# Two chunk buffers in place of four in the SSD stage of a retention and Mamba-2 step

## The diff under test

`SL`, the number of chunk buffers, goes from 4 to 2. Everything that is indexed by `c % SL`, the count that `loaded` waits for, and the distance `c + SL` of the fetch follow from it: chunk c's buffer, once gated, now receives chunk c+2 and not c+4, and the phase begins with two chunks loaded instead of four. The transfers and the work on the engines are the same.

```diff
@@ -1309,7 +1309,7 @@
     NX = W // P
     with ExitStack() as ctx:
         DH = 2
-        SL = 4
+        SL = 2
         bc = sb(ctx, "s_bc", [P, SL, 2, P], F32)
         zx = sb(ctx, "s_zx", [P, SL, 2, NX, P], F32)
         cr = sb(ctx, "s_cr", [P, SL, SHG, P], F32)
```

## The program it belongs to

```python
def step(s, inp):
    qc, kc, vc, lac = inp
    cum = jnp.cumsum(lac, axis=1)
    ...
    decay = jnp.exp(jnp.where(mask, diff, -jnp.inf))
    scores = jnp.einsum('bihd,bjhd->bhij', qc, kc) * decay
    intra = jnp.einsum('bhij,bjhe->bihe', scores, vc)
    cross = jnp.einsum('bihd,bhde->bihe', qc, s) * jnp.exp(cum)[..., None]
    tail = jnp.exp(cum[:, -1:, :] - cum)
    s_new = jnp.exp(cum[:, -1, :])[..., None, None] * s + jnp.einsum('bjhd,bjh,bjhe->bhde', kc, tail, vc)
    return s_new, intra + cross
...
y = (y + xs * d_skip[:, None]).reshape(b, L, SSM_DINNER)
g = y * jax.nn.silu(z)
g = _rms(g.reshape(b, L, SSM_GROUPS, SSM_DINNER // SSM_GROUPS)).reshape(b, L, SSM_DINNER)
```

## Baseline

| | before |
|---|---|
| median of 3 runs | 2537.31 us (2534.93 to 2539.39) |
| profiled execution, its own time | 2532.14 us |
| span of the profile | 2530.4 us |
| mean granted TensorE clock | 0.936 |
| busy over the span: TensorE, VectorE, ScalarE, GpSimd | 88%, 41%, 31%, 20% |
| stretch 1900 to 1960 us (SSD): TensorE, VectorE busy of 60 us | 47.72, 51.15 us |
| the same stretch: granted TensorE clock, DMA share | 0.89, 0.65 |
| first and last gate of a chunk (`s_gn`, line 1685) start at | 1887.1, 2283.9 us |

### Profiler output for the unedited kernel

The page is one execution under the profiler, slowest core; times in us unless marked ns, Lnnn a source line. Parts: engine busy times, 40 slices in busy tenths (PEclk is TensorE's granted clock), DMA queues, the critical chain, the costliest instruction groups (busy, mean ns, idle before and its releaser), DMA issues. The chain is left out here.

```text
span 2530.4 us, 46071 instructions
## 1 busy us (share of the span) xinstructions
PE 2238.6 (88%) x16118; PEld 2090.5 (83%) x16118; DVE 1028.8 (41%) x1513; ACT 781.1 (31%) x1503; POOL 504.5 (20%) x747
## 2 busy tenths in 40 slices
PE   5999999999699988996699999999927777788996
PEld 4999999999466767996599999999926666667995
DVE  4354101111244442111412255555528888883112
ACT  5111111222233332001311134433326656662002
POOL 1222000000344441000200000000016666661000
PEclk8999999999899998998799999999958888888997
DMA  5222322221767654222122222222136665664215
GB/s 194 77 79 92 112 85 86 92 96 61 199 200 213 204 173 145 80 70 100 40 86 85 93 87 85 94 94 85 70 85 157 158 159 143 148 150 130 79 60 168
DMA packets 427452, 291.87 MB, mean 115 GB/s; under 512 B 115856, under 2 KB 388880, under 8 KB 427312
## 3 DMA queue, kind: packets, MB, share of 16 engines
q1 hardware_dynamic: 379560, 262.44, 34.9%
q10 hardware_dynamic: 47808, 28.32, 3.6%
HBM read 190.50 MB, written 100.20 MB: 115 GB/s over the span
## 5 line engine op out<-in xcount | busy, mean ns | idle before, releaser
L471 PE MATMUL p1acc_ps<-xn1hi,p1whi 128*128 128x272 f32 x1536 | 256.3, 289 | 12.1 <-DVE xn1lo L170 7.8
L471 PE MATMUL p3acc_ps<-xn2hi,p3whi 128*128 128x272 f32 x1536 | 255.6, 288 | 4.1 <-DVE p3wlo L531 4.1
L471 PE MATMUL p1acc_ps<-xn1lo,p1whi 128*128 128x272 f32 x1536 | 255.6, 288 | 0.0
L471 PE MATMUL p3acc_ps<-xn2lo,p3whi 128*128 128x272 f32 x1536 | 255.5, 288 | 0.0
L471 PE MATMUL p1acc_ps<-xn1hi,p1wlo 128*128 128x272 f32 x1536 | 255.4, 288 | 0.0
L471 PE MATMUL p3acc_ps<-xn2hi,p3wlo 128*128 128x272 f32 x1536 | 255.1, 288 | 0.0
L471 PEld LDWEIGHTS p1acc_ps<-xn1hi,p1whi 128*128 128x128 f32 x1536 | 216.3, 189 | 14.0 <-issue 9.0
L471 PEld LDWEIGHTS p3acc_ps<-xn2hi,p3whi 128*128 128x128 f32 x1536 | 216.3, 189 | 4.8 <-DVE p3wlo L531 4.8
L524 DVE TENSOR_TENSOR p1wlo<-p1raw,p1whi 128x1024 fp32r<-128x1024 f32 x47 | 57.6, 1225 | 398.2 <-ACT p1whi L376 398.0
L471 PEld LDWEIGHTS p1acc_ps<-xn1lo,p1whi 128*128 128x128 f32 x1536 | 216.6, 189 | 0.0
L471 PEld LDWEIGHTS p1acc_ps<-xn1hi,p1wlo 128*128 128x128 f32 x1536 | 216.6, 189 | 0.0
(11 more groups left out here) (290 smaller groups left out, 4161.7 us busy)
## 6 DMA issues: line engine op xcount, KB each, us to landing
ret_proj<-p1res SPq DMA_DIRECT2D x48, 544.0 KB, 5.0
ssd_proj<-p3res SPq DMA_DIRECT2D x48, 544.0 KB, 2.7
p1raw<-in_ret_w_in SPq DMA_DIRECT2D x47, 512.0 KB, 4.7
p3raw<-in_ssm_w_in SPq DMA_DIRECT2D x47, 512.0 KB, 3.8
r_vg<-ret_proj SPq DMA_DIRECT2D x64, 256.0 KB, 3.5
r_sin<-in_state_ret SPq DMA_DIRECT2D x32, 512.0 KB, 5.2
out_ret_sample<-r_sout ACTq DMA_DIRECT2D x32, 512.0 KB, 4.8
s_zx<-ssd_proj SPq DMA_DIRECT2D x128, 128.0 KB, 2.3
```

The costliest lines, as they stand in the source:

```text
L471: mm = nc.tensor.matmul(acc_ps[:, s, b, 0:TB], wt[:, s, k, :], x[:, k, b * TB:(b + 1) * TB], start=(k == 0 and j == 0), stop=(k == K - 1 a ...
```

## Expected

A loop from gate through fetch to next gate was to bound the SSD stage: 11.3 us plus 0.7 for the clock, 12.0 against 5.0. 336 plus 32 less 8 gave about +360 us: 2895 us, between 2820 and 2985.

## Measured

The kernel now needs 15.7% more time.

With two chunk buffers the kernel takes 2936.66 us (2932.56 to 2940.11) against 2536.88 us: ratio 1.1575, 95% interval 1.1555 to 1.1595, some 400 us slower.

The account below looks back on a forecast made before the run.

Parts of the forecast that it names:

- the loop from one gate to the next: SSD stage: fetching chunk c+2 only after gating chunk c was to make each step 12.0 us in place of 5.0.
- two steps ahead cover nothing: SSD stage: TensorE wants chunk c+2 0.25 us after chunk c's gate starts, before its fetch could land, so none is hidden.
- The rival: SSD stage: the fetch is covered by two steps' work, 10 us against 5.8, leaving 2537 us; chance of same time 0.02.
- 1.9 us to the last issue: SSD stage, each step: from a gate's end to the issue of the last of four transfers, 1.9 us.
- 3.9 to landing: SSD stage, each step: from the issue of the last transfer until it lands, 3.9 us.
- 2.3 from the turn to the end of the intra term: SSD stage, each step: TensorE's work from turning the chunk to the intra term's end, 2.3 us.
- 2.8 for outputs and gate: SSD stage, each step: from the first output instruction to the gate's end, 2.8 us.
- 0.4 for handing over: SSD stage, each step: handing over between the parts, some 0.4 us.
- 0.7 for the lower clock: SSD stage, each step: TensorE, idle about half, works partly at clock 0.50; up to 2.3 us possible, 0.7 taken.
- the stretches around the samples: SSD stage: two already longer steps per group hide part of the fetch; 4 us a group, 32 us in all.
- the 48 gaps from chunk 1 to chunk 7: SSD stage: six steps in each of 8 groups, each 7.0 us longer, cost 336 us.
- the last fetches fall away: SSD stage: fetches no longer needed at the end take 8 us off the added time.

## Review

### Why the prediction was right, and where its sum fell short

**The main cause.** The kernel became 400 us slower because the fetch of a chunk moved into the loop from one gate to the next. A chunk's buffer is free once GpSimd has gated the chunk (multiplied its outputs by z), and a chunk is first used when TensorE turns it (transposes it). With two buffers the gate of chunk c releases the fetch of chunk c+2, and TensorE turns that chunk before it computes what the outputs of chunk c+1 need. With all four buffers kept, but each chunk fetched only two steps ahead, the kernel took 2938.83 us, as with two buffers (2936.66): it is the release, not the storage. With four buffers and a distance of three steps the loop closes over two gates, and the kernel took 2569.02 us.

**That two steps ahead cover nothing was right.** The prediction read it from the order of work: TensorE turned chunk c+2 only 0.25 us after the gate of chunk c had begun, so a fetch released by that gate had to come late by its full length. After the change TensorE waits for the data of every one of 64 chunks, 432 us in all; before, it waited for two, at the phase's start, 44 us. Of the 404 us by which the stage grew, 318 are time in which TensorE stands idle (88.5 us before, 406.8 after), and 86 are its matmuls, longer at the lower clock. The rival, that two steps of 5 us hide a fetch of 6 us, would have left the time at 2537 us; it took 2936.66. Counting steps is not enough, since the step in which the chunk is needed first begins with it. With the turn, the mask and the values moved behind the work on the chunk before, two buffers took 2684.01 us: the same release, but a fetch overlapped with that work.

**The terms of the loop.** For the loop from the end of one gate to the end of the next, the prediction said 1.9 us to the last issue, 3.9 to landing, 2.3 from the turn to the end of the intra term, 2.8 for outputs and gate, 0.4 for handing over, 0.7 for the lower clock: 12.0 us. In one measured loop, of 12.84 us, issue took 1.91, and landing with the handing over up to the turn 4.27, against 4.3. TensorE's part took 4.28, not 3.0 (2.3 with its 0.7 for the clock): this is the term that was mis-sized. Outputs and gate took 2.38, less than the 2.8 read from the profile before, which gave back a third of it. That loop is a long one. Over the 47 gaps from chunk 1 to chunk 7 of a group behind which a chunk was still awaited, the four parts averaged 1.88, 4.19, 4.12 and 2.37 us: 12.56 in place of 4.99, so 7.6 us more and not 7.0.

**The clock.** After its wait for the data, 6.55 us without a matmul in the loop measured, TensorE begins the chunk at a granted clock of 0.50, the lower of its two levels (1.2 and 2.4 GHz); the first instruction of the turn took 0.44 to 0.45 us in every one of the 64 chunks, against 0.27 in a stretch at clock 1.00 before the change. The same matmuls from the turn to the intra term took 4.4 us there and 2.4 at clock 1.00. With 24 matmuls put into each wait to keep the clock up, the gates came 11.0 us apart in place of 12.65 (medians), and the kernel took 2882.38 us, one execution on another chip. So the clock is a second effect, of 63.5 us over the stage, net of what the filling cost there; the wait that causes it is the first. The Trainium skill, page "TensorE: Matmul & The Clock Gate", section "HAM oscillation — how this bites in real kernels", describes just this: waits for transfers between short bursts of matmuls make each burst start at the low clock. The trace agrees, with 0.50 in the loop and 0.71 over the stage. The prediction allowed up to 2.3 us for the clock and took 0.7; the loop of 12.84 us paid 2.0 (4.28 against 2.3), the average gap 1.8 (4.12). Not every chunk paid as much, since in some the clock came back midway: the intra term took 1.91 us at a granted clock of 0.50 in one chunk and 1.53 us at 0.68 in the next. The gaps differ by their fetch as well, with 3.7 to 5.6 us from the last issue to the turn.

**The rest of the sum.** The prediction put 4 us a group, 32 us, on the stretches around the samples; these grew by 49.5 (+32.0 from chunk 0 to chunk 1, -4.2 and +21.7 around the samples). For the 48 gaps from chunk 1 to chunk 7 it said 336 us, less 8 as the last fetches fall away; they grew by 355.7, all of it in 47 of them, while the last, behind which nothing is fetched, stayed at 3.87 us. Together 405 us in the profiles against 360. The time of 2936.66 us lies inside the stated range of 2820 to 2985, 42 above the 2895 predicted.

### What to carry to other kernels

How far ahead a buffer is fetched is to be measured from the instruction that frees it to the first instruction that needs the new data, on the timeline: if the second comes right behind the first, in steps counted "two ahead", nothing is hidden. Then compare the loop (release, issue, landing, and all work from the first use to the next release) with the number of gates over which it closes, times the present pace; here a loop of 10.6 to 12.8 us against 5.0 (distance two: 2936.66 us), 10.0 (three: 2569.02 us) and 15.0 (four: 2536.88 us), which tells all three outcomes. Where buffers are short, moving the first use of a new chunk behind the work on the chunk before buys overlap without storage, if not all of it: two buffers took 2684.01 us so, on a chip where four took 2543.95. "Double-buffer", as the Trainium skill's page "Trainium Kernel Development and Optimization", section "Best Practices", has it, hid none of the fetch from TensorE here (2936.66 us; 0.00 us of matmul in a wait of 6.1 us) until the order of use allowed it (2684.01 us).

### What was not expected of the hardware

A transfer's time to landing depended on the order of issue: z and x, 128 KB each, landed 2.2 us after their issue when issued before the broadcast sums and 3.3 us when issued behind them on the same queue, so that putting the slowest transfer first saved 20 us (2916.4 us, one execution) and not the 90 hoped for. And a float32 matmul of 128x128 left two records in the trace: 40 of them in a row, put into the wait to keep TensorE busy, showed as 80 and took 9.09 us, 0.23 us each, longer than the wait of some 6 us that they were to fill.
